# Stick-breaking attention: masking by a zero in the scan and a GpSimd select instead of mask matmuls

## What was changed

The mask matmuls go, and with them their two constants. A new constant, `going_on`, is 1 at allowed keys and 0 at the last allowed key and at all masked ones; it takes the place of the ones as the factor of the running sum, so that the sum starts anew at the last allowed key. GpSimd sets the masked weights of the diagonal blocks to zero after ScalarE's exponential, and TensorE's transposes wait for GpSimd (`sb_masked`) instead of ScalarE. The rope table `cs` moves into the fourth weight buffer. The diff, without the removed constants:

```diff
-        cs = sb("cs", [P, 2, S], c=a2)
         W = sb("W", [P, 4, 1280], c=a2)
+        cs = W[:, 3, 0:2 * S].rearrange("p (a n) -> p a n", a=2)
+        going_on = sb("going_on", [P, S], c=a2)
...
         def _(pool):
             g = nc.gpsimd
 
+            def sb_zero(st, l):
+
+                pool.wait_ge(sb_weights_ready, 3 * (4 * l + st["p"]) + st["i"] + 1)
+                for n in CHUNKS[st["i"]][2]:
+                    c = ZOFF[n] + P * n
+                    w = W[:, 2 * (st["p"] % 2):2 * (st["p"] % 2) + 2, c:c + P]
+                    last = g.affine_select(out=w, in_=w, compare_op=ALU.is_gt, fill=0.0, base=0,
+                                           pattern=[[0, 2], [-1, P]], channel_multiplier=1)
+                last.then_inc(sb_masked, 1)
...
                 if s in (MID + 1, MID + 3):
 
-                    for ws in [plan["layer", (s - MID - 1) // 2][i] for i in POOL_LOW[(s - MID - 1) // 2]]:
-                        low_part(ws["t"] + 2)
+                    l = (s - MID - 1) // 2
+                    if l == 0:
+                        g.memset(going_on[:], 1.0).then_inc(const_f, 1)
+                        pool.wait_ge(const_f, 2)
+                        g.affine_select(out=going_on[:], in_=going_on[:], compare_op=ALU.is_gt, fill=0.0, base=S - P - 1,
+                                        pattern=[[-1, S]], channel_multiplier=1).then_inc(const_ready, 1)
+                    for at, ws in enumerate(plan["layer", l]):
+                        scored, turned = steps_of(ws, "sb_qk"), steps_of(ws, "sb_t")
+                        if turned and turned[0]["i"] == 2:
+                            sb_zero(last_round[l, turned[0]["p"]], l)
+                        if len(scored) == 1:
+                            sb_zero(first_round[l, scored[0]["p"]], l)
+                        if at in POOL_LOW[l]:
+                            low_part(ws["t"] + 2)
+                        if len(scored) == 1:
+                            sb_zero(second_round[l, scored[0]["p"]], l)
...
-                        last = v.tensor_tensor_scan(rev(w, z0, z1), ones[:].to_broadcast([P, z1 - z0]), rev(w, z0, z1), 0.0, ALU.mult, ALU.add)
+                        last = v.tensor_tensor_scan(rev(w, z0, z1), rev(going_on, S - z1 + z0, S), rev(w, z0, z1), 0.0, ALU.mult, ALU.add)
...
-                        mm(scores(st, head, n), queries[rows_, p, P * n:P * n + P], keys[rows_, p, 0:P * (n + 1)],
-                           start=n > 0, stop=True, skip_group_check=n == 0)
-                for n in CHUNKS[i][2]:
-                    for head in range(2):
-                        last = mm(scores(st, head, n)[:, P * n:P * n + P], identb[:], mask_sb[:], start=False, stop=True, skip_group_check=True)
+                        last = mm(scores(st, head, n), queries[rows_, p, P * n:P * n + P], keys[rows_, p, 0:P * (n + 1)],
+                                  start=n > 0, stop=True, skip_group_check=n == 0)
                 last.then_inc(z_done, 1)
...
-                pe.wait_ge(sb_weights_ready, 3 * (4 * l + p) + (1, 1, 2, 2, 3)[i])
+                pe.wait_ge(sb_masked, 3 * (4 * l + p) + (1, 1, 2, 2, 3)[i])
```

More of the change, by code:

```diff
@@ L168, in build @@
         ident = sb("ident", [P, P])
-        identb = sb("identb", [P, P], BF16)
         ones = sb("ones", [P, 1])
@@ L172, in build @@
         eps_w = sb("eps_w", [P, P])
-        mask_sb = sb("mask_sb", [P, P], BF16)
         mask_df = sb("mask_df", [P, 512])
@@ L262, in build @@
         sub_ms_ready, sub_rsqrt_ready, df_out_ready = sem("sub_ms_ready"), sem("sub_rsqrt_ready"), sem("df_out_ready")
-        sb_guarded, sb_summed = sem("sb_guarded"), sem("sb_summed")
+        sb_guarded, sb_summed, sb_masked = sem("sb_guarded"), sem("sb_summed"), sem("sb_masked")
         softplus_ready, sb_logs_ready, sb_weights_ready = sem("softplus_ready"), sem("sb_logs_ready"), sem("sb_weights_ready")
@@ L328, in build @@
         pool_tiles = [plan["layer", l][at]["t"] + 2 for l in range(DEPTH) for at in POOL_LOW[l]]
-        last_round, second_round = ({(l, st["p"]): st for l in range(DEPTH) for s in plan["layer", l] for st in s["steps"]
-                                     if st["op"] == "sb_qk" and st["i"] == i} for i in (2, 1))
+        last_round, second_round, first_round = ({(l, st["p"]): st for l in range(DEPTH) for s in plan["layer", l] for st in s["steps"]
+                                     if st["op"] == "sb_qk" and st["i"] == i} for i in (2, 1, 0))
         def round_of(st):
@@ L481, in _ @@
             g.memset(ident[:], 0.0)
-            g.memset(identb[:], 0.0)
             g.memset(ones[:], 1.0)
@@ L486, in _ @@
             g.memset(mask_sw[:], 0.0)
-            g.memset(mask_sb[:], 0.0)
             g.memset(mask_df[:], 0.0)
@@ L494, in _ @@
             g.memset(mask_df[0:64, 448:512], NEG)
-            for m in (ident, identb):
-                g.affine_select(out=m[:], in_=m[:], compare_op=ALU.not_equal, fill=1.0, base=0,
-                                pattern=[[-1, P]], channel_multiplier=1)
+            g.affine_select(out=ident[:], in_=ident[:], compare_op=ALU.not_equal, fill=1.0, base=0,
+                            pattern=[[-1, P]], channel_multiplier=1)
             g.affine_select(out=mask_sw[:, 0:P], in_=mask_sw[:, 0:P], compare_op=ALU.is_gt, fill=NEG,
@@ L501, in _ @@
             g.affine_select(out=mask_sw[:, P:256], in_=mask_sw[:, P:256], compare_op=ALU.is_ge, fill=NEG,
-                            base=0, pattern=[[-1, P]], channel_multiplier=1)
-            g.affine_select(out=mask_sb[:], in_=mask_sb[:], compare_op=ALU.is_gt, fill=NEG,
                             base=0, pattern=[[-1, P]], channel_multiplier=1).then_inc(const_ready, 1)
@@ L540, in _ @@
                     pool.wait_ge(result_taken, before)
-                    pool.dma_start(cs[:], rope_table).then_inc(cs_landed, 16)
+                    pool.dma_start(cs, rope_table).then_inc(cs_landed, 16)
                 if s:
@@ L1056, in sb_logs @@
                 dve.wait_ge(sb_guarded, n)
+                if n == 1:
+                    dve.wait_ge(const_ready, 2)
                 for b in CHUNKS[st["i"]][2]:
```

## The program it belongs to

```python
def block(args):
    qblk, qp = args
    z = jnp.einsum('bhqd,bhkd->bhqk', qblk, kh).astype(jnp.float32) * scale
    strict = kpos[None, :] < qp[:, None]
    log_beta = jax.nn.log_sigmoid(z)
    log_keep = jnp.where(strict, jax.nn.log_sigmoid(-z), 0.0)
    between = lax.cumsum(log_keep, axis=log_keep.ndim - 1, reverse=True) - log_keep
    w = jnp.where(strict, jnp.exp(log_beta + between), 0.0)
    return jnp.einsum('bhqk,bhkd->bhqd', w.astype(vh.dtype), vh)
```

## Baseline

| | before |
|---|---|
| time, median of 3 runs | 1651.09 us (1650.61 to 1651.24) |
| profiled execution: time, span | 1651.25 us, 1649.4 us |
| TensorE matmul busy | 1570.8 us (95%) |
| VectorE busy | 922.3 us (56%) |
| ScalarE busy | 697.2 us (42%) |
| GpSimd busy | 230.3 us (14%) |
| TensorE busy from 540 to 640 us (stick-breaking, layer 0) | 92.95 of 100 us |

### One profiled run, no edit

How to read it: one execution, slowest core, us unless ns; L and a number is a source line. 1 busy time by engine, 2 the same in 40 slices (tenths; PEclk the granted TensorE clock), 3 DMA queues, 4 the chain that set the end, 5 groups by cost and what they waited for, 6 DMA issues and landing times.

```text
span 1649.4 us, 21028 instructions
## 1 busy us (share of the span) xinstructions
PE 1570.8 (95%) x7937; PEld 1272.8 (77%) x7937; DVE 922.3 (56%) x1467; ACT 697.2 (42%) x1180; POOL 230.3 (14%) x167
## 2 busy tenths in 40 slices
PE   5998999999789899999999999989899999999998
PEld 4766888877667677888888888767677888888886
DVE  7666557576655786643434345655776543434343
ACT  4356542545353674432323234453574432323232
POOL 3000222022512222100000002122222100000001
PEclk8999999999999999999999999999999999999999
DMA  4201233322211112233323232221112233323331
GB/s 144 92 28 52 80 100 96 102 97 78 76 52 52 52 52 74 93 102 103 102 84 100 97 102 76 83 71 52 52 52 63 91 103 102 102 77 102 102 102 51
DMA packets 127270, 135.62 MB, mean 82 GB/s; under 512 B 2442, under 2 KB 120788, under 8 KB 127188
## 3 DMA queue, kind: packets, MB, share of 16 engines
q1 hardware_dynamic: 126084, 133.19, 24.7%
q0 software_dynamic: 288, 1.05, 0.2%
q10 hardware_dynamic: 816, 0.30, 0.1%
HBM read 132.43 MB, written 2.10 MB: 82 GB/s over the span
## 4 chain that ended last, share of the span: by engine, by line
PE 79%; DVE 12%; issue 4%; ACT 3%; DMA 1%; POOL 1%; SPq 0%; DVEq 0%; POOLq 0%; ACTq 0%
PE U L1405 22%; PE U L1407 22%; PE U L1406 22%; DVE W L1060 3%; PE U L1448 2%; PE U L1450 2%; PE U L1449 2%; DVE pr L938 1%; PE O L1647 1%; PE O L1631 1%; PE Z L1576 1%; PE Z L1591 1%; DVE pr L956 1%; DVE WL L888 1%; DMA raw<-in_attn_w_in 1%
## 5 line engine op out<-in xcount | busy, mean ns | idle before, releaser
L1405 PE MATMUL U<-XH,WL 128*128 128x512 f32 x976 | 386.9, 396 | 5.8 <-issue 5.1
L1407 PE MATMUL U<-XH,WH 128*128 128x512 f32 x976 | 381.4, 391 | 0.0
L1406 PE MATMUL U<-XL,WH 128*128 128x512 f32 x976 | 380.9, 390 | 0.0
L1405 PE MATMUL U<-MH,WL 128*128 128x512 f32 x848 | 339.0, 400 | 1.9 <-DVE tb L1280 1.7
L582 ACT ACTIVATE WH<-raw 128x1024 fp32r<-128x1024 f32 x246 | 257.4, 1050 | 191.7 <-PE U L1407 173.7
L1407 PE MATMUL U<-MH,WH 128*128 128x512 f32 x848 | 332.9, 393 | 0.0
L1406 PE MATMUL U<-ML,WH 128*128 128x512 f32 x848 | 332.7, 392 | 0.0
L888 DVE TENSOR_TENSOR WL<-raw,WH 128x1024 fp32r<-128x1024 f32 x210 | 269.7, 1284 | 64.9 <-ACT WH L582 54.2
L1405 PEld LDWEIGHTS U<-XH,WL 128*128 128x128 f32 x976 | 184.0, 188 | 45.4 <-issue 8.4
L1407 PEld LDWEIGHTS U<-XH,WH 128*128 128x128 f32 x976 | 183.8, 188 | 39.1
L1406 PEld LDWEIGHTS U<-XL,WH 128*128 128x128 f32 x976 | 184.2, 189 | 36.2
(11 more groups left out here) (211 smaller groups left out, 1759.5 us busy)
## 6 DMA issues: line engine op xcount, KB each, us to landing
raw<-in_w_ff SPq DMA_DIRECT2D x64, 1024.0 KB, 5.3
raw<-in_w_in SPq DMA_DIRECT2D x24, 1024.0 KB, 5.1
raw<-in_attn_w_in SPq DMA_DIRECT2D x10, 1024.0 KB, 5.2
raw<-in_pool_w_in SPq DMA_DIRECT2D x8, 1024.0 KB, 5.4
raw<-in_w_o SPq DMA_DIRECT2D x8, 1024.0 KB, 5.0
raw<-in_attn_w_out SPq DMA_DIRECT2D x4, 1024.0 KB, 5.0
raw<-in_pool_w_out SPq DMA_DIRECT2D x4, 1024.0 KB, 4.9
xin<-in_x SPq DMA_DIRECT2D x2, 1024.0 KB, 7.8
```

The lines of the kernel that those rows point to most:

```text
L1405: mm(o, wl, xh, start=first, stop=False, **kw)
L1406: mm(o, wh, xl, start=False, stop=False, **kw)
L1407: return mm(o, wh, xh, start=False, stop=last, **kw)
```

## On the chip

Run time stayed within half a per cent, up by 0.22%.

The changed kernel takes 1653.29 us, the median of 20 runs (1651.07 to 1656.05); beside it the kernel before took 1649.94 us, also the median of 20 (1647.60 to 1651.72). The ratio is 1.0022, 95% interval 1.0016 to 1.0028: 3.4 us slower. The forecast was 1655 us.

What follows compares the result with a forecast made beforehand. TensorE was taken to bound the kernel, except one stop per pair in the stick-breaking stage. Selects' 7.3 us minus mask matmuls' 3.4 gave about 4 us more: 1655 us, range 1649 to 1661.

Steps and rivals of the forecast that it cites:

- The mask matmuls: Stick-breaking stage: 64 mask matmuls removed from TensorE, two exposed groups per pair giving 0.43 us, 3.4 us over 8 pairs.
- What bounds the stage: Stick-breaking stage: TensorE bounds it except one stop per pair of heads, before the transposes of the second round's weights.
- the other rounds have time to spare: Stick-breaking stage: the first and third rounds were said to have microseconds to spare.
- the group hidden by the stop: Of a pair's three groups of mask matmuls, the one ahead of TensorE's stop, whose removal was said to gain nothing.
- The selects: GpSimd between exponential and second-round transposes: two selects of 0.45 us each, delaying 0.45 to 1.1 us per pair, 7.3 taken.
- the case with a scan in between: Second round: one VectorE scan (0.63 us) slips in between GpSimd's two selects, making the delay 1.1 us per pair.
- the other at 0.45: Second round: no scan between GpSimd's two selects, so the transposes move 0.45 us later per pair.
- GpSimd and VectorE holding each other up: Stick-breaking stage: scans and GpSimd's subtraction already delay each other, four scans taking 4.57 us instead of about 2.5.
- two waits in a row: Before second-round transposes: TensorE waits for the last exponential (12.6 us in 8 stops), then the transpose bank's eviction (9.8 in 8).

## Afterwards

### Why the prediction was right

**What bounds the stage, and the main cause: right.** The prediction said that TensorE stops once per pair before the transposes of the second round's weights, and that GpSimd's selects would come to lie in that stop. They do, and they are the main cause of the 3.4 us (1649.94 to 1653.29 us, ratio 1.0022, 1.0016 to 1.0028). With the selects of the second round alone left out, half of all, the changed kernel took 1646.92 us, 6.4 us less (ratio to the kernel before 0.9985, 0.9975 to 0.9994); with all selects left out it took 1648.59 us, 4.7 us less. That the other rounds have time to spare was right too: from the first scores to the last transposes the first layer takes 89.46 us with their selects alone and 89.45 without any.

**The mask matmuls: right, a little too large.** The term was 3.4 us: the group hidden by the stop left out, the starts of the neighbours instead of the recorded 219 ns, which would have made 14 us of 64 matmuls. Measured are 2.7 us (1651.29 us with masks, the moved rope table and the new scan factor but no selects, 1648.59 us without the masks), 2.9 us with the selects in place (1656.23 and 1653.29 us), both known to some 2 us. The first layer's trace gives 1.36 us, for two layers 2.7; the second layer's own 2.80 us holds a difference of the clock besides. That one group is hidden by the stop shows in the second pair: from the third round's scores to the second round's transposes it takes 6.91 us with the masks and 6.90 us without.

**The selects: right in kind, too large in size.** The term was 0.45 to 1.1 us per pair, 7.3 us for eight. A select of 256 columns took 0.406 us against the estimate of 0.45. The delay, from the third round's scores to the second round's transposes, is by the traces with and without selects 0.63, 0.72, 0.25 and 0.29 us in the four pairs of the first layer, 1.9 us, or 3.8 us in two layers. The stops say the same: 10.3 us in all without masks and selects, 14.2 us with the selects. By the medians the selects cost 4.7 us without the masks (1653.29 against 1648.59 us) and 4.9 us with them (1656.23 against 1651.29 us). The prediction weighted the case with a scan in between heavily and priced it at 1.1 us, the other at 0.45; the first case came in the first two pairs, where two selects took 1.15 and 1.21 us and the delay was 0.63 and 0.72. In the third and fourth they took 0.77 us and the delay was 0.25 and 0.29, since VectorE reached its scans only after them (in the third pair at 610.76 us against 610.75).

**GpSimd and VectorE holding each other up: right, and already in the kernel before.** In the second pair four scans took 4.57 us beside GpSimd's subtraction in the kernel before and 4.58 us in the changed one, and two selects took 1.21 us where a scan ran beside them, 0.77 where not. The Trainium skill, SBUF — State Buffer, section "Who interferes with whom", says that a VectorE instruction with two SBUF inputs contends with a GpSimd instruction that reads SBUF. The same page, section "Summary: rules for kernel authors", says that the second of such a pair to issue blocks until the first finishes. The scan and the select are such a pair here, and the trace agrees that they hold each other up: 1.21 against 0.77 us.

**The balance.** The terms were 7.3 - 3.4 = 3.9 us; measured are 3.4 us, and the two errors, both on the high side, cancel in part. By the kernels with and without masks and selects, 4.7 - 2.7 is 2.0 us; by the delays of the traces, 3.8 - 2.7 is 1.1 us. So it is partly luck that the forecast came within 0.5 us. The other 1.4 us are the difference between the kernel before and the one with only the rope table moved and the scan's factor changed (ratio 1.0010, 1.0001 to 1.0019), a term that the prediction did not have. That kernel's trace keeps both stick-breaking layers within 0.04 us of before, but the two traced executions took the same time (1651.25 and 1651.29 us). The cause stays open, and so does whether there is one: runs of one kernel spread over some 4 us.

**What the prediction did not name: the clock.** The selects lengthen the stop of the second pair from 0.95 to 1.67 us and that of the first from 2.71 to 3.36 us. After the first pair's stop TensorE ran at 1.2 GHz for a while (granted 0.50 over 3 us in the changed kernel) in 15 of the 16 layers traced. With the first pair's selects left out, the clock fell after the second pair's stop in one layer (granted 0.65 and 0.78 in the two stretches of 3 us around and after its end, 92.36 us for the layer) and stayed at 1.00 in the other (90.76 us). So the clock can fall or hold after the same instructions. It can be why removing the second round's selects gains 6.4 us where their delay is 3.8. The mean granted clock, on record for 128 executions of these kernels, points the same way. Within one and the same kernel the executions with the lower clock took longer, by 0.75 us for each 0.001 on average, and the mean is 0.9879 for the changed kernel and 0.9892 without the second round's selects. By that I estimate 1.0 us of the 2.6 for the clock; it is a correlation, and the scatter of the medians (1.7 us between the two kernels that the traces make equal) can hold the rest. That the first pair's stop carries it is neither shown nor excluded. Leaving out that pair's selects alone gained 1.6 us (1651.71 us), by the ratios 2.3 us; adding them alone cost 1.0 us (1647.91 against 1646.92), by the ratios nothing (0.9985 both). The delay alone is 1.3 us for two layers, with the clock 2 to 2.6 were expected.

**One reading was wrong, without harm.** The prediction took 12.6 us and 9.8 us of idle time before the transposes as two waits in a row. They are one set of 8 stops, recorded once by the weight load and once by the matmul. The sum of the prediction went by the timeline and did not use them.

### What to carry to other kernels

Work that is moved from a busy engine to an idle one is free only where its result has time to spare: here 16 of 32 selects showed no price and 16 lay in the one wait that TensorE could not fill, though GpSimd was busy only 15% of the span. Price removed matmuls by the distance of their neighbours' starts (0.33 us for four) and not by their recorded durations (4 x 0.219). Before putting two instructions of GpSimd in such a wait, look at what VectorE starts in the same microsecond.

### What the runs showed of the hardware

The clock after the first pair's long stop comes back at two different times in the same program. In windows of 3 us from 3 us before the transposes on, the changed kernel in layer 1 and then in layer 2 (window, its length, busy time of PE, PEld, DVE, ACT and POOL with the number of instructions, then the granted clock, and the share and rate of the DMA):

```profile
563.78:566.78 3.00, 0.00 (x0) 0.00 (x1) 2.93 (x5) 1.54 (x2) 1.15 (x2) 0.94 0.81 313
566.78:569.78 3.00, 3.00 (x8) 1.22 (x8) 1.07 (x2) 1.11 (x2) 0.41 (x1) 0.50 0.00 0
569.78:572.78 3.00, 3.00 (x28) 2.40 (x26) 0.69 (x1) 2.77 (x3) 0.00 (x0) 0.99 0.00 0
...
1182.38:1185.38 3.00, 0.01 (x1) 0.01 (x1) 2.93 (x5) 1.54 (x2) 1.15 (x2) 0.81 0.83 322
1185.38:1188.38 3.00, 3.00 (x8) 1.22 (x8) 1.06 (x2) 1.11 (x2) 0.41 (x1) 0.50 0.03 5
1188.38:1191.38 3.00, 3.00 (x11) 2.29 (x10) 0.00 (x0) 2.77 (x3) 0.00 (x0) 0.55 0.00 0
```

The stop is 3.36 us in one and 3.35 us in the other. In layer 1 the clock (0.50 is 1.2 GHz) is back after 3 us, in layer 2 it stays down nearly 3 us longer; in that stretch 11 matmuls run instead of 28 (they are of several lengths). The kernel before has the same two cases after its stop of 2.71 us. Its windows from 3 to 6 us after the transposes began, in layer 1 and in layer 2:

```profile
567.37:570.37 3.00, 3.00 (x25) 2.51 (x26) 0.60 (x1) 2.58 (x3) 0.00 (x0) 0.91 0.00 0
...
1185.77:1188.77 3.00, 3.00 (x11) 2.29 (x10) 0.00 (x0) 2.48 (x3) 0.00 (x0) 0.50 0.00 0
```

Its layers took 90.85 and 92.19 us, 1.3 us apart with the same instructions. The Trainium skill, TensorE: Matmul & The Clock Gate, section "What's actually happening", says that the number of matmuls at the low clock differs between runs of one kernel. Here it differs between two layers of one run: about 8 matmuls in layer 1 of the changed kernel, about 19 in layer 2. So a difference of 1.3 us between two single traces need not be one of the kernels.
